# Three projections of a core's own tiles done between the two passes of a fused decoder layer, and its small constants loaded as one array

### What is the reference?

```python
h = rms_norm(x, norm1_w)
hq, hf, hi, hg, fq, fk, fv, ff = split(h @ w_in)        # 512 columns each, ff has 8
# recurrence: S_t = diag(f_t) S_{t-1} + (1 - f_t) i_t^T ;  o_t = S_t^T q_t
f = lb + (1 - lb) * sigmoid(hf)
o_a = rms_norm(recurrence(hq * 128**-0.5, f, hi), hgrn_norm_w) * silu(hg)
# attention: logit[t, s] = q_t . k_s / 8 + sum_{s < j <= t} log f_j, causal
q, k = rms_norm(heads(fq), q_norm_w), rms_norm(heads(fk), k_norm_w)
log_f = log_sigmoid(ff + f_bias)
o_b = softmax(q k^T / 8 + decays, causal) @ heads(fv)
x = x + concat(o_a, o_b) @ w_out
x = x + relu(rms_norm(x, norm2_w) @ w_up)**2 @ w_down
```

### Which lines change?

The products of the own tiles with FQ (attention queries), HG (output gate) and HI (recurrence inputs) move from the start to between the passes. The two own tiles of x are loaded, scaled and cut a second time for it. The weight group HI, which was loaded twice (for the own tiles and for the earlier tiles), is loaded once. The four state products of the recurrence, which need HI, move from the loop to the end of the first pass and are done together. The lower bounds, norm weights, bias, gate weights and padding, which were seven loads, become columns of one array laid out by the host and are loaded at once. Buffers that are needed up to the end of the first pass are placed at the high end of the memory.

```diff
-HQ, HG, FQ, HF0, HI0, FK, FV, HF, HI, OUT0, OUT1 = range(11)
+HQ, HF0, FK, FV, FQ, HG, HI, HF, OUT0, OUT1 = range(10)
-SAME = {HF: HF0, HI: HI0}
+SAME = {HF: HF0}
-SLOT = [g % 2 if g <= OUT1 else (2, 1, 0)[(g - UP[0]) % 3] for g in range(GROUPS)]
+SLOT = [g % 2 if g <= HF else (g + 1) % 2 if g <= OUT1 else (2, 1, 0)[(g - UP[0]) % 3] for g in range(GROUPS)]
-OWN_GROUPS = (HQ, HG, FQ, HF0, HI0, FK, FV)
-JOBS = [(g, n) for g in OWN_GROUPS for n in range(OWN)] + [(g, n) for n in range(OWN, TT) for g in (FK, FV)]
+AGAIN = (FQ, HG, HI)
+JOBS = [(g, n) for g in (HQ, HF0, FK, FV) for n in range(OWN)] + [(g, n) for n in range(OWN, TT) for g in (FK, FV)]
+JOBS += [(g, n) for g in AGAIN for n in range(OWN)]
+SECOND = TT + OWN
...
 # SyncE, start
-        load_group(sp, c, inp["weights"], HG, (0, 1))
+        load_group(sp, c, inp["weights"], HF0, (0, 1))
         load_tokens(0)
-        load_group(sp, c, inp["weights"], HG, (2, 3))
-        sp.dma_start(c.lb[:], bcast(inp["lower_bounds"], BANK)).then_inc(lb_in, 16)
+        load_group(sp, c, inp["weights"], HF0, (2, 3))
         load_tokens(1)
-        sp.dma_start(c.qk_w[:, 0, :], bcast(inp["q_norm_w"], FD)).then_inc(c.small_in, 16)
-        sp.dma_start(c.qk_w[:, 1, :], bcast(inp["k_norm_w"], FD)).then_inc(c.small_in, 16)
-        sp.dma_start(c.hgrn_w[:], bcast(inp["hgrn_norm_w"], P)).then_inc(c.small_in, 16)
-        sp.dma_start(f_bias[:], bcast(inp["fox_f_bias"], FH)).then_inc(consts_in, 16)
-        sp.dma_start(ff_raw[:], inp["ff_weights"]).then_inc(ff_in, 16)
-        sp.dma_start(pad[:], inp["pad"]).then_inc(pad_in, 16)
-        load_group(sp, c, inp["weights"], FQ)
+        sp.dma_start(c.small[:], inp["small"]).then_inc(c.small_in, 16)
+        load_group(sp, c, inp["weights"], FK)
         tiles.load(sp, OWN)
         load_tokens(OWN)
-        for g in (HF0, HI0, FK):
-            load_group(sp, c, inp["weights"], g)
...
 # SyncE, at the end of the first pass
         sp.dma_start(cum_out, cb_t[:]).then_inc(c.cum_stored, 16)
-        store_turn(TURNS + TT - 1)
-        load_group(sp, c, inp["weights"], HI, (2, 3))
+        load_group(sp, c, inp["weights"], HG, (2, 3))
+        store_turn(TT - 1)
+        tiles.load(sp, SECOND)
+        tiles.load(sp, SECOND + 1)
+        load_group(sp, c, inp["weights"], HI, (0, 1, 2))
+        store_turn(TT)
+        load_group(sp, c, inp["weights"], HI, (3,))
+        store_turn(TT + 1)
+        load_group(sp, c, inp["weights"], HF)
...
 # VectorE, start
+        lower_bounds()
+        cut_lo_dve(nc, dve, c, FK, (0, 1))
+        lower_bounds_left()
+        forget(0)
+        cut_lo_dve(nc, dve, c, FK, (3,))
         dve.wait_ge(c.dve_made, 7)
         dve.wait_ge(ff_hi, 1)
-        nc.vector.tensor_tensor(ff_cat[:, :, FH:2 * FH], ff_raw[:], ff_cat[:, :, 0:FH].bitcast(F32), ALU.subtract).then_inc(ff_ready, 1)
-        lower_bounds()
-        cut_lo_dve(nc, dve, c, FQ, (0, 1))
-        output_gate(0)
-        cut_lo_dve(nc, dve, c, FQ, (3,))
-        lower_bounds_left()
-        output_gate(1)
-        cut_lo_dve(nc, dve, c, HF0)
-        weigh_heads(FQ, 0)
-        norm_heads(FQ, 0)
-        weigh_heads(FQ, 1)
-        cut_lo_dve(nc, dve, c, HI0, (0, 1))
-        norm_heads(FQ, 1)
-        cut_lo_dve(nc, dve, c, HI0, (3,))
-        forget(0)
+        nc.vector.tensor_tensor(ff_cat[:, :, FH:2 * FH], c.ff, ff_cat[:, :, 0:FH].bitcast(F32), ALU.subtract).then_inc(ff_ready, 1)
         forget(1)
...
 # VectorE, at the end of the first pass
         tiles.scale(dve, TT + 1)
-        low_turn(TURNS + TT - 1)
+        tiles.cut_lo(dve, TT + 1)
+        cut_lo_dve(nc, dve, c, HG, (0, 1))
+        low_turn(TT - 1)
+        cut_lo_dve(nc, dve, c, HG, (3,))
+        weigh_heads(FQ, 0)
+        norm_heads(FQ, 0)
+        tiles.scale(dve, SECOND)
+        low_turn(TT)
+        weigh_heads(FQ, 1)
+        norm_heads(FQ, 1)
+        cut_lo_dve(nc, dve, c, HI)
+        low_turn(TT + 1)
+        output_gate(0)
+        output_gate(1)
+        cut_lo_dve(nc, dve, c, HF, (0, 1))
+        inputs(0)
+        cut_lo_dve(nc, dve, c, HF, (3,))
+        tiles.cut_lo(dve, SECOND)
+        inputs(1)
+        within.dve_states(dve)
...
 # GpSimd, at the end of the first pass
-        cut_lo_pool(nc, pool, c, HF)
+        for g in (FQ, HG):
+            cut_lo_pool(nc, pool, c, g)
+        for n in range(OWN):
+            rstd_of_heads(FQ, n)
+        for g in (HI, HF):
+            cut_lo_pool(nc, pool, c, g)
...
 # ScalarE, at the end of the first pass
+        cut_hi(nc, act, c, HG, (0, 1))
+        copy_turn(TT - 1)
+        cut_hi(nc, act, c, HG, (2, 3))
+        square_heads(FQ, 0)
+        copy_turn(TT)
+        square_heads(FQ, 1)
+        cut_hi(nc, act, c, HI)
+        copy_turn(TT + 1)
+        sigmoid(HG, 0, sig[:], sig_done, 0)
+        act.wait_ge(g_step, 1)
+        sigmoid(HG, 1, sig[:], sig_done, 1)
+        cut_hi(nc, act, c, HF)
+        tiles.cut_hi(act, c, SECOND)
...
 # TensorE, start
         job(HQ, 1)
-        for g in (HG, FQ):
-            for n in range(OWN):
-                job(g, n)
         job(HF0, 0)
-        turn(0)
         job(HF0, 1)
-        job(HI0, 0)
-        turn(1)
-        job(HI0, 1)
         gates(0)
         job(FK, 0)
...
 # TensorE, at the end of the first pass
-        pe.wait_ge(c.acc_free, len(JOBS) - 1)
-        tiles.product(pe, c, acc[:, 0, :], HF, TT, True, range(DT // 2))
-        turn(TURNS + TT - 1)
+        job(FQ, 0, range(DT // 2))
+        turn(TT - 1)
         pe.wait_ge(gl_dve, 6)
         nc.tensor.transpose(misc[:, P:2 * P], cb[:], c.ident[:]).then_inc(gl_pe, 1)
+        job(FQ, 0, range(DT // 2, DT))
+        job(FQ, 1)
+        job(HG, 0, range(DT // 2))
+        turn(TT)
+        job(HG, 0, range(DT // 2, DT))
+        job(HG, 1, range(DT // 2))
+        turn(TT + 1)
+        job(HG, 1, range(DT // 2, DT))
+        for n in range(OWN):
+            job(HI, n)
+        pe.wait_ge(c.acc_free, len(JOBS) - 1)
+        tiles.product(pe, c, acc[:, 0, :], HF, SECOND, True, range(DT // 2))
+        pe.wait_ge(c.acc_free, len(JOBS))
+        within.pe_states(pe)
...
 # SyncE, second pass
         sp.wait_ge(c.cum_stored, 16)
+        for k in range(2):
+            sp.wait_ge(c.v_stored[k], 16 * TT // 2)
         load_sums(0)
         c.wait_turns(sp)
         head_keys.load(sp, 0, slice(S - 2 * P, S))
-        for k in range(2):
-            sp.wait_ge(c.v_stored[k], 16 * TT // 2)
+        head_keys.load_queries(sp, 0)
         load_values(0)
...
 # ScalarE, then VectorE, second pass
-        cut_hi(nc, act, c, HI, (0, 1))
-        tiles.cut_hi(act, c, TT + 1)
+        tiles.cut_hi(act, c, SECOND + 1)
         forget(0)
-        cut_hi(nc, act, c, HI, (2, 3))
...
-        cut_lo_dve(nc, dve, c, HI, (0, 1))
-        tiles.cut_lo(dve, TT + 1)
+        tiles.scale(dve, SECOND + 1)
+        tiles.cut_lo(dve, SECOND + 1)
         forget(0)
-        cut_lo_dve(nc, dve, c, HI, (3,))
```

More of the change, by code:

```diff
@@ L55 @@
 POOL_PAIR = PAIRS - 2
[L57 removed]
+SLOT = [g % 2 if g <= HF else (g + 1) % 2 if g <= OUT1 else (2, 1, 0)[(g - UP[0]) % 3] for g in range(GROUPS)]
 BEFORE = [max((b for b in range(g) if SLOT[b] == SLOT[g]), default=None) for g in range(GROUPS)]
[L61 to L62 removed]
+AGAIN = (FQ, HG, HI)
+JOBS = [(g, n) for g in (HQ, HF0, FK, FV) for n in range(OWN)] + [(g, n) for n in range(OWN, TT) for g in (FK, FV)]
+JOBS += [(g, n) for g in AGAIN for n in range(OWN)]
+SECOND = TT + OWN
 JOB = {job: j for j, job in enumerate(JOBS)}
 PARTS = S // BANK
+SMALL = {"lb": BANK, "qk_w": 2 * FD, "hgrn_w": P, "f_bias": FH, "ff": DT * FH, "pad": FH * TT}
+SMALL_AT = {name: sum(list(SMALL.values())[:i]) for i, name in enumerate(SMALL)}
 def three_pass(nc, out, l_hi, l_lo, r_hi, r_lo, first, last):
@@ L82, in __init__, with late @@
     def __init__(self, nc, base):
-        self.nc, self.next, self.places = nc, (base + 31) // 32 * 32, {}
+        self.nc, self.next, self.places, self.next_late = nc, (base + 31) // 32 * 32, {}, LATE
+    def late(self, name, shape, dt=F32):
+        assert self.next_late == LATE or self.next <= LATE
+        size = 4
+        for n in shape[1:]:
+            size *= n
+        at, self.next_late = self.next_late, self.next_late + size
+        return self.nc.alloc_sbuf_tensor_at(name, shape, dt, offset=at)
     def put(self, name, shape, dt=F32, over=None, skip=0):
@@ L111, in __init__ @@
         self.eps_fd, self.eps_p, self.eps_dm = (sb(n, [P, cols]) for n, cols in (("eps_fd", FH), ("eps_p", HH), ("eps_dm", 1)))
-        self.qk_w, self.hgrn_w = sb("qk_w", [P, 2, FD]), sb("hgrn_w", [P, P])
-        self.lb, self.one_less = sb("lb", [P, BANK]), sb("one_less", [P, BANK])
+        self.small, self.one_less = sb("small", [P, sum(SMALL.values())]), sb("one_less", [P, BANK])
+        self.lb, self.hgrn_w, self.f_bias = (self.packed(n) for n in ("lb", "hgrn_w", "f_bias"))
+        self.qk_w = self.packed("qk_w").rearrange("p (two e) -> p two e", two=2)
```

(114 more changed lines are left out.)

60 lines of the change are left out of this document (22 added, 38 removed).

### What does the profiler show before the change?

How to read it: one execution, slowest core, us unless ns; L and a number is a source line. 1 busy time by engine, 2 the same in 40 slices (tenths; PEclk the granted TensorE clock), 3 DMA queues, 4 the chain that set the end, 5 groups by cost and what they waited for, 6 DMA issues and landing times.

```text
span 820.1 us, 11328 instructions; the slowest of 8 cores (809.9 to 820.1 us)
## 1 busy us (share of the span) xinstructions
PE 783.3 (96%) x4335; PEld 659.7 (80%) x4335; DVE 513.2 (63%) x760; ACT 397.0 (48%) x557; POOL 221.1 (27%) x226
## 2 busy tenths in 40 slices
PE   4889899999999999689999999999999999999998
PEld 3677688888787877478888888888887988889996
DVE  5587456686768567467566565646677776556541
ACT  4454353433425134556566656566654665434530
POOL 2144226441514213321212141212412223122210
PEclk9989999999999999799999999999999999999999
DMA  8774546435253447644550705152524767555521
GB/s 239 203 246 152 159 117 214 145 98 173 91 166 105 133 109 192 189 125 123 199 165 27 193 26 142 52 141 65 180 78 127 224 222 240 189 192 169 182 74 52
DMA packets 58838, 121.37 MB, mean 148 GB/s; under 512 B 4640, under 2 KB 33824, under 8 KB 56864
## 3 DMA queue, kind: packets, MB, share of 16 engines
q1 hardware_dynamic: 58784, 120.64, 48.6%
HBM read 105.88 MB, written 14.75 MB: 147 GB/s over the span
## 4 chain that ended last, share of the span: by engine, by line
PE 81%; DMA 7%; DVE 5%; issue 2%; ACT 1%; POOL 1%; SPq 1%; DVEq 0%; ACTq 0%
PE banks L69 16%; PE banks L70 16%; PE banks L71 16%; DMA raw<-in_weights 5%; PE banks L1698 4%; PE banks L1780 4%; PE banks L1779 4%; PE banks L1777 4%; PE banks L1686 3%; PE banks L1674 2%; PE banks L1671 2%; PE banks L443 2%; PE banks L1650 1%; DMA kst<-keys 1%; DVE w_lo L179 1%
## 5 line engine op out<-in xcount | busy, mean ns | idle before, releaser
L69 PE MATMUL banks<-w_hi,x_hi 128*128 128x512 f32 x488 | 198.6, 407 | 1.4 <-DVE x_lo L250 1.4
L70 PE MATMUL banks<-w_lo,x_hi 128*128 128x512 f32 x488 | 193.1, 396 | 0.0
L71 PE MATMUL banks<-w_hi,x_lo 128*128 128x512 f32 x488 | 193.1, 396 | 0.0
L179 DVE TENSOR_TENSOR w_lo<-raw,w_hi 128x1024 fp32r<-128x1024 f32 x63 | 94.8, 1524 | 45.1 <-ACT w_hi L174 45.0
L174 ACT CAST w_hi<-raw 128x1024 fp32r<-128x1024 f32 x84 | 85.4, 1048 | 63.2 <-DMA raw<-in_weights 48.4
L71 PEld LDWEIGHTS banks<-w_hi,x_lo 128*128 128x128 f32 x488 | 92.0, 189 | 22.3
L69 PEld LDWEIGHTS banks<-w_hi,x_hi 128*128 128x128 f32 x488 | 91.9, 188 | 21.9 <-issue 2.4
L70 PEld LDWEIGHTS banks<-w_lo,x_hi 128*128 128x128 f32 x488 | 92.1, 189 | 19.3
L179 POOL TENSOR_TENSOR w_lo<-raw,w_hi 128x1024 fp32r<-128x1024 f32 x21 | 54.6, 2598 | 163.7 <-ACT w_hi L174 163.7
L245 ACT CAST x_hi<-x_raw 128x1024 fp32r<-128x1024 f32 (+1 forms) x31 | 31.6, 1019 | 97.3 <-DVE x_raw L234 97.3
L1459 DVE TENSOR_TENSOR a_pt_lo<-banks,a_pt_hi 128x512 fp32r<-128x512 f32 x64 | 41.1, 684 | 47.2 <-ACT a_pt_hi L1299 47.1
(11 more groups left out here) (241 smaller groups left out, 1722.3 us busy)
## 6 DMA issues: line engine op xcount, KB each, us to landing
raw<-in_weights SPq DMA_DIRECT2D x108, 512.0 KB, 4.7
x_raw<-in_x_t SPq DMA_DIRECT2D x29, 512.0 KB, 4.9
p_x_tok<-in_x_tok SPq DMA_DIRECT2D x16, 512.0 KB, 5.5
keys<-p_turned SPq DMA_DIRECT2D x16, 512.0 KB, 3.3
a_cb<-gate_sums SPq DMA_DIRECT2D x8, 1024.0 KB, 8.9
kst<-keys SPq DMA_DIRECT2D x14, 512.0 KB, 6.2
values<-p_v_stage SPq DMA_DIRECT2D x16, 256.0 KB, 3.3
a_v_raw<-values SPq DMA_DIRECT2D x4, 1024.0 KB, 12.7
```

Source lines behind the costliest of these rows:

```text
L69: nc.tensor.matmul(out, l_hi, r_hi, start=first, stop=False)
L70: nc.tensor.matmul(out, l_hi, r_lo, start=False, stop=False)
L71: return nc.tensor.matmul(out, l_lo, r_hi, start=False, stop=last)
L179: ops.tensor_tensor(c.w_lo[SLOT[g]][:, 2 * k:2 * k + 2, :], c.raw[:, k], c.w_hi[SLOT[g]][:, 2 * k:2 * k + 2, :].bitcast(F32), ALU.subtract ...
```

### How long did it take before?

| | |
|---|---|
| time, median of 3 runs | 821.1 us (818.92 to 822.27) |
| span of the profiled execution, slowest core | 820.1 us (all cores: 809.9 to 820.1) |
| TensorE matmul busy | 783.3 us, 96% |
| VectorE busy | 513.2 us, 63% |
| ScalarE busy | 397.0 us, 48% |
| GpSimd busy | 221.1 us, 27% |
| chain that ended last | PE 81%, DMA 7%, DVE 5%, issue 2% |
| bytes moved | 121.37 MB, mean 148 GB/s |

### Did it help?

Run time went up by 1.2%.

The kernel became slower: 828.9 us (median of 4 runs, 828.7 to 830.0) against 820.0 us of the kernel before in the same runs; the ratio is 1.0125, 95% interval 1.0099 to 1.0151. The profiled execution has a span of 828.0 us on the slowest core; TensorE runs 4335 matmuls in both and is busy for 785.2 us of that span, against 783.3 us of 820.1 us before: of the 7.9 us by which the span grew, 6.0 us are idle time of TensorE and 1.9 us are matmuls that took longer.

What follows compares the result with a forecast made beforehand. The prediction took TensorE, busy for 96% of the span, to bound the kernel. Its terms, -6 at the start, -9 at the wait for keys and +8 for new waits, summed to -7: 814 us, between 805 and 824.

Steps and rivals of the forecast that it cites:

- a start shorter by 6 us: At the start: the 3.24 us wait vanishes and 3 us of the 5.89 us wait for a late weight group go.
- 9 us gained where TensorE waits for the first keys: Between the passes: the moved products, about 34 us, cover the 6.86 us idle and about 2.5 us of half clock.
- 8 us lost to new waits between the passes: Between the passes: TensorE waits for query norm, output gate and three weight groups through one buffer; 8 us lost.
- The old wait for the keys: Between the passes: TensorE idles 6.86 us for the first keys, about 2.5 us more lost to slow clock; to be covered.
- four waits of about 2 us: Between the passes: waits on the new chains of query norm, output gate and weight groups, sized from the 3.24 us wait.
- 3.24 us wait at the start: Before 98.51 us TensorE idles because VectorE is late; it should vanish as work leaves VectorE and ScalarE.
- the other outcome: Between the passes: HG, HI and HF arrive late, 26 us lost instead of 8, about 832 us; chance of slower 0.17.
- this order: At the start: gate weights stand behind the next group's cuts on VectorE, so only 3 of 5.89 us count as gained.
- The one load of the small constants: At the start: one contiguous load closes the hole in the transfers and brings the next weight group about 5 us earlier.

### Why was the prediction wrong?

The forecast was 814 us, a gain of 7 us; the kernel took 828.9 us, a loss of 9 us. The forecast added up three terms: a start shorter by 6 us, 9 us gained where TensorE waits for the first keys, and 8 us lost to new waits between the passes. The profiles give, as means of the eight cores, about 1.4 us, 6.8 us and 16.6 us for them, and 0.4 us more in the feed-forward part: 8.8 us lost.

1. **Main cause: the products were moved to where their weights come late.** Between the passes the stage grew by 47.3 us (mean of the cores). The moved products are 33.8 us of that and about 2 us are small work that moved with them. The old wait for the keys, 5.1 us in the mean, went away in the same stage, so the new waits and the slow clock cost about 16.6 us. On the core that is slowest after the change the stage grew from 19.7 to 70.7 us (stretch, its us, busy time and instructions of TensorE's matmuls, its weight loads, VectorE, ScalarE and GpSimd, granted clock, DMA share, GB/s; before, then after):

```profile
312.40:332.10 19.70, 12.70 (x53) 9.26 (x53) 11.56 (x13) 11.21 (x13) 2.49 (x2) 0.93 0.83 207
274.90:345.60 70.70, 54.02 (x213) 42.30 (x214) 36.56 (x38) 25.16 (x29) 16.82 (x13) 0.88 0.65 175
```

TensorE's idle time grew from 7.0 to 16.7 us, and the time of its matmuls by 41.3 us: 33.8 us of products, about 2 us of the small work, and the other 5.5 us or so because they ran at the slow clock. The two longest waits, 6.35 and 5.70 us, end when VectorE has cut the late weight groups HG and HF and gets to the work queued behind them. Three kernels run on another chip show that late weights are the cause. The change unaltered took 65.8 us in this stage there; with the last half of HG and all of HI and HF cut to an eighth of their bytes it took 56.8 us, and with the same bytes, but the last half of HG and all of HF issued earlier in the queue, 58.5 and 59.4 us in two profiles. So of the 13.5 us by which the stage grew beyond the moved products, about 9 us (measured on the other chip) are owed to weights in flight, and 6.4 to 7.3 us come back when the loads no longer stand in the one ordered queue behind stores that wait for other engines. About 2 us of the rest are the small work.

2. **The step that failed: "four waits of about 2 us".** The prediction priced the new waits at 8 us in all. There were four, but of 2.21, 6.35, 2.28 and 5.70 us on the slowest core, 16.5 us in all. The 2 us were taken from a 3.24 us wait at the start that ended with VectorE's work; the two long waits hang on loads. The prediction did name the other outcome, weights of HG, HI and HF arriving late with half clock behind each wait, at 832 us; it took that for the unlikely side. What it did not do is walk the queue: the loads of HG stand behind a store that waits for the gate sums, the loads of HF behind one that waits for the query norm, and both orders are in the diff.

3. **Half clock was left out of the new waits.** The prediction counted it as a gain where the old wait for the keys vanished (2.5 us) and not as a cost behind the new ones, where it took about 5.5 us on the slowest core. Between 290 and 340 us the slowest core had 10 us windows at 0.69, 0.83, 0.85 and 0.81.

4. **The gain from the old wait was read from one core.** The prediction counted 9 us for it, a wait of 6.86 us and its half clock. That wait was the longest of the eight cores; the others had 4.1 to 6.1 us, the mean is 5.1 us. It did vanish, as forecast, and so did the slow clock behind it: the attention stage became 1.7 us shorter in the mean, at a granted clock of 1.00 instead of 0.99.

5. **The start gave 1.4 us instead of 6.** The first stage became 3.4 us shorter than the moved products account for, and about 2 us of that is the small work that only moved to the stage behind it. The wait of 3.24 us before the gates of the second tile went, as forecast. But the wait before the first gate product grew to 6.84 us, since the gate weights now stand behind FK's on ScalarE and VectorE; with them put first the start took 272.3 us instead of 275.3 us. The prediction saw this order and sized it at about 3 us lost. The one load of the small constants, counted as a gain, showed none in the time: the kernel before with only that edit has a ratio of 0.9998 (0.9972 to 1.0023), with other waits at the start beside the one that shrank.

6. **What a repair is worth is not what its stage gains.** With the last half of HG and all of HF issued earlier in the queue, the stage between the passes was 6.4 us shorter than in the unaltered change on the same chip. Yet the feed-forward stage rose from 193.8 to 199.2 us, with the granted clock down to 0.91 to 0.95; the slowest core of the profiled execution gained 3.7 us, and the time went from 832.4 to 827.2 us, still 0.5% above the kernel before.

### What carries over to other kernels?

Before products are moved to fill an idle stretch, follow the loads that feed them through the queue, one by one: what buffer each needs, who frees it, and which store stands ahead of it. Here 33.8 us of work went in to fill a wait of 5 us, but it needed 2 MB of fresh weights for each 11 us, through one buffer and one ordered queue, and the waits that this made cost more than the one that was filled. Count the slow clock behind each new wait as well, and read a wait's size on all cores, not on the slowest alone.

### What did the runs show of the hardware?

The clock of TensorE fell in the feed-forward stage with TensorE busy without a break, on several cores in the same microseconds of their spans. In the change with the last half of HG and all of HF issued earlier, all four cores of the first die (0 to 3) had 0.81 from 680 to 690 us; core 3 (stretch, its us, busy by engine, PEclk, DMA share, GB/s):

```profile
680.00:690.00 10.00, 10.00 (x40) 8.33 (x40) 7.88 (x8) 5.54 (x7) 2.66 (x1) 0.81 0.57 190
```

Of the two levels, 1.2 and 2.4 GHz (0.50 and 1.00 in the records), a mean of 0.81 could be a mixture. Here it is not: the clock records of this trace hold a third value, 0.8125, on cores 0 to 3 for about 15 us at a time, five or six times in the stage, and the spacing of the matmuls agrees. At half clock, behind the wait for HF in the kernel after, matmuls of 512 columns start 0.42 to 0.43 us apart:

```profile
328.47 0.63 PE L294 MATMUL banks<-w_hi,x_lo 128*128 128x512 f32 x1
328.90 0.63 PE L293 MATMUL banks<-w_hi,x_hi 128*128 128x512 f32 x1
329.32 0.63 PE L294 MATMUL banks<-w_hi,x_lo 128*128 128x512 f32 x1
```

TensorE's timeline where the clock comes back from 0.81: they start 0.26 to 0.27 us apart ahead of it and 0.23 to 0.24 us behind it.

```profile
689.67 0.43 PE L79 MATMUL banks<-w_lo,a_u_hi 128*128 128x512 f32 x1
689.93 0.43 PE L80 MATMUL banks<-w_hi,a_u_lo 128*128 128x512 f32 x1
690.20 0.43 PE L78 MATMUL banks<-w_hi,a_u_hi 128*128 128x512 f32 x1
...
691.17 0.40 PE L79 MATMUL banks<-w_lo,a_u_hi 128*128 128x512 f32 x1
691.40 0.39 PE L80 MATMUL banks<-w_hi,a_u_lo 128*128 128x512 f32 x1
691.63 0.39 PE L78 MATMUL banks<-w_hi,a_u_hi 128*128 128x512 f32 x1
```

The spacing is about 12% wider at 0.81, where the ratio of the clocks alone would make it 23%; what else spaces the matmuls at the full clock was not tried.

The Trainium skill (TensorE: Matmul & The Clock Gate, Part 1) states a third level, 13/16 of the clock, 0.81, to which a peak-current limit holds a whole die once three of its cores run dense matmuls. The traces agree with the level. They do not show it hold a whole die: with the loads issued earlier, cores 0 and 1 were at 1.00 from 750 to 760 us, while cores 2 and 3 of the same die were at 0.81; the drops came alike on two cores at a time. Nor do they agree that three busy cores are enough: the unaltered change ran the same stage on the same chip at 1.00 for most of it (core 3 had 0.81 from 650 to 660 us and 1.00 in every 10 us window from 670 to 800 us), with all cores as busy. On the chip of the result above, the records of both profiles, before and after the change, hold no 0.81 at all. On the chip of the experiments the drops were many where the cores entered the stage within 3 to 6 us of each other, and few where they were 10 us or more apart. That the closeness itself is the cause was not tried by itself and stays open, and so does what sets the two chips apart.
